# A two-layer hybrid backbone: modulation products as column strips on TensorE, and attention by pairs of heads in two row halves

## The chip, the cores and the metric

The kernel runs on one core of a Trainium2 chip. The metric is the time of one execution on the device, in microseconds (us). Engines are called TensorE (PE in the profile), VectorE (DVE), ScalarE (ACT), GpSimd (POOL) and SyncE (SP); SP and POOL only issue transfers here.

## What is computed

Two layers over 256 latent and 256 context tokens of width 1024, all in float32. Cut to what matters here:

```python
for layer in range(2):
    sh1, sc1, g1, sh2, sc2, g2 = split(silu(c) @ w_ada[layer] + b_ada[layer], 6)
    mod_c = split(silu(c_ctx) @ w_ada[layer][:, :n*D] + b_ada[layer][:n*D], n)      # n = 6, last layer 2
    xn = modulate(rmsnorm(h, norm1_g[layer]), sh1, sc1)                             # the context likewise
    bg, cg, hu, q, k, v = split(xn @ w_in[layer])       # 512, 512, 512, 512, 128, 128 columns
    q, k = rope(rmsnorm_64(q)), rope(rmsnorm_64(k))     # 8 query heads, 2 key heads of 64
    y_conv = bg * conv3(cg * hu)
    y_attn = attention(q, k, v, kc, vc, sink[layer])    # latent queries: window and all context keys
    h = h + g1 * (concat(rmsnorm(y_conv), rmsnorm(y_attn)) @ w_out[layer])
    h = h + g2 * ffn(modulate(rmsnorm(h, norm2_g[layer]), sh2, sc2))   # SwiGLU, then top 2 of 8 experts
```

In layer 0 the context tokens run through everything as well; in layer 1 they give keys and values only.

## The kernel before

Each large product is made of three passes (high and low halves of both operands, `product`, L306 to L308). A chunk is 256 columns of weights: SP loads it (`raw`, a ring of two), ACT writes its high half (`split_hi`, L273), DVE its low half (`split_lo`, L279), and PE runs 48 matmuls of 512 columns (256 in layer 1). The input projection has nine chunks. Chunk j+1 can be split once chunk j-1 has been multiplied. Between the chunks stand the steps of the query and key norms and of the rotation (`qk_pe`, `qk_act`, `qk_dve`): sums of squares (L609), a reciprocal on DVE (L636), the rotation (L602), the copies of keys to both row halves (L614, four matmuls, `kd`) and the turned values (L619).

**Modulation of layer 0.** Its groups are made in three phases. Phase 0 (SH1, SC1) is made before the first chunk on PE, as strips: `ada0_pe` (L396) multiplies a 128x32 stationary operand, which holds both conditioning vectors, with 512 columns, and four such matmuls write partitions 0, 32, 64 and 96 of one bank. Phase 1 (G1, SH2, SC2) is made on DVE during the input projection, and phase 2 (G2) during the output projection: POOL loads pieces of 128x1024 into a ring of two (`ada_load`), and DVE multiplies each with the conditioning scalars of both streams and adds (`ada_step`, L385 and L387, one instruction a stream and a piece). Then PE sums the partitions (`mod_rows`, L413), ACT copies a row, PE turns it (`mod_cols`, L430), DVE adds the bias (`mod_out`). `mod_rows(1)` stands in PE's queue after chunk 8 and ahead of attention.

**Attention.** A unit is one head and one block of 128 queries: 32 units in layer 0 (16 of latent queries with 512 keys, 16 of context queries with 256), 16 in layer 1. Each engine runs one loop over the units u, in its own order written out by hand. PE: scores of u (L678, into bank u%2, with a mask matmul L682 for latent queries), the turning of the probabilities of u-1 (L692), the product with the values of u-2 (L706). DVE: maximum (L746), its negative (L750), the denominator and reciprocal of u-1, every second copy of turned probabilities (L666), one step of the convolution for each unit (three in layer 1), and after these the norms. ACT: exponential (L723), the other copies (L729), the output copy (L735), the squares. The queries stand in `z` two heads to a tile, 64 partitions each. The keys in `kd` stand in two copies for each key head, each with zeros in the half that belongs to the other query head, so that one score is a product over all 128 partitions:

```python
last = pe.matmul(s, z[:, 12 + hd // 2, b * P:(b + 1) * P],
                 kd[:, hd // (HEADS // N_KV), hd % 2, k0 * P:k1 * P], start=True, stop=True)
```

The scores of u wait for the exponential of u-2, which frees their bank. The norm of the convolution and the output norms follow in the same loop (`own_norms_*`), and the output projection starts behind it.

Of the kernel before, what the change touches and what calls it, by code (L numbers as in the profile page):

```python
# [15 lines left out]
P = 128  # L16
# [46 lines left out]
C_BONES = C_DUP + 4 * P  # L63
# [11 lines left out]
def constant_table(np):  # L75
# [10 lines left out]
    for p in range(P):  # L86

        if p % 32 < 16:
            t[p + 16, C_ROT + p] = -1.0
        else:  # L90
            t[p - 16, C_ROT + p] = 1.0
        for g in range(2):

            t[HD * g + p % HD, C_DUP + (2 * g + p // HD) * P + p] = 1.0
# [28 lines left out]
def hybrid_backbone(nc, x, c, ctx, c_ctx, w_ada, b_ada, norm1_g, norm2_g, w_in, conv_w, q_norm_g, k_norm_g,  # L123
# [5 lines left out]
    with ExitStack() as stack:  # L129
# [42 lines left out]
        cs_wide, o2 = at("cs_wide", o2, [P, KT, 32])  # L172
# [22 lines left out]
        kd, o = at("kd", A, [P, 2, 2, TOK])  # L195
        vtok, o = at("vtok", o, [P, NBLK, P])
        acc_mix, rows_at = at("acc_mix", o, [P, 6, D])
        mod_row, _ = at("mod_row", rows_at, [16, TOK])
# [136 lines left out]
        def normed(layer, norm):  # L335
# [7 lines left out]
            dict(layer=0, groups=[G1, SH2, SC2], both=3),  # L343
            dict(layer=0, groups=[G2], both=1),
# [3 lines left out]
        ada_base = [0, 0]  # L348
        for ph in ADA[1:]:
            ada_base.append(ada_base[-1] + KT * len(ph["groups"]))  # L350
# [5 lines left out]
        def acc_at(phase, stream, gi):  # L356
            v = sums(phase).index((stream, gi))
            return acc_mix[:, v, :] if phase < 3 else acc[:, v + (6 if phase == 4 else 0), :]
# [12 lines left out]
        def ada_step(dve, phase, k0, i=0, gis=None):  # L371
            ph = ADA[phase]
            n = len(ph["groups"])
            for gi in gis or range(n):
                if k0 == 0 and gi == 0 and phase < 4:
                    dve.wait_ge(sem("mod_sum"), phase)
# [15 lines left out]
        def ada0_pe(pe, k):  # L392
            if k % 2 == 0:
                pe.wait_ge(sem(f"ada0_in{k // 2}"), 32)
# [3 lines left out]
            if k == KT - 1:  # L398
                last.then_inc(sem("mod_sum"), 1)

        def ada0_cols(pe):
            pe.wait_ge(sem("mod_row"), 1)
            for q in range(4):
                last = pe.transpose(ps[:, COL_BANK, q * P:(q + 1) * P], rows0[:, q * P:(q + 1) * P], ident)
# [13 lines left out]
        def mod_row_act(act, phase):  # L418
            act.wait_ge(sem("mod_sum"), phase + 1)
            if phase == 0:  # L420
                act.activation(rows0[:, :], ps[:, 0, :], ACT.Copy).then_inc(sem("mod_row"), 1)
                return
            n = 2 * len(sums(phase))
# [10 lines left out]
        def mod_out(dve, phase):  # L434
# [4 lines left out]
            for s in range(2):  # L439
# [5 lines left out]
                if phase == 0:  # L445
                    src = ps[:, COL_BANK, :].rearrange("p (q b s) -> p s b q", q=4, b=4)[:, s, :, :]
# [128 lines left out]
        ADA_AT = {0: (0,), 1: (1,), 2: (2,), 3: (3,), 5: (4,), 6: (5,), 7: (6,), 8: (7,)}  # L575
        KD_AT, VT_AT = 7, 8

        def qk_act(act, layer, c):
# [13 lines left out]
            if c == KD_AT:  # L592
                for i in range(4):
                    act.wait_ge(sem("kd_ps"), 4 * layer + i + 1)
                    act.activation(kd[:, i // 2, i % 2, :], ps[:, 4 + i, :], ACT.Copy).then_inc(sem("kd"), 1)

        def qk_pe(pe, layer, c):
            for i in QK_ROT.get(c, ()):
                pe.wait_ge(sem("qk_hat"), QK * layer + i + 1)
                if i >= 2:  # L600
                    pe.wait_ge(sem("qk_rs"), QK * layer + i - 1)
                pe.matmul(ps[:, 4 + i % 2, 0:SEQ], rot, z[:, 12 + i, 0:SEQ], start=True, stop=True).then_inc(  # L602
# [8 lines left out]
            if c == KD_AT:  # L611
                pe.wait_ge(sem("qk_done"), QK * layer + QK)
                for i in range(4):
                    pe.matmul(ps[:, 4 + i, :], const[:, C_DUP + i * P:C_DUP + (i + 1) * P], z[:, 16, :],  # L614
                              start=True, stop=True).then_inc(sem("kd_ps"), 1)
            if c == VT_AT:
                pe.wait_ge(sem("kd"), 4 * layer + 3)
# [23 lines left out]
        def qk_turn(dve, layer, j):  # L641
            lat = z[:, 12 + j, 0:SEQ]
            dve.wait_ge(sem("qk_rot"), QK * layer + j + 1)
            dve.tensor_tensor(tn[:, j % 2, :], ps[:, 4 + j % 2, 0:SEQ], sin, ALU.mult).then_inc(
# [15 lines left out]
        def pt_copy(eng, layer, v, out_of):  # L660
            k0, k1 = unit_keys(units(layer)[v][1])
            n = (k1 - k0) * P
            eng.wait_ge(sem(f"pt_ps{layer}"), v + 1)
            if v >= 2:
                eng.wait_ge(sem(f"o_ps{layer}"), v - 1)
            out_of(pt[:, v % 2, 0:n], ps[:, 2 + v % 2, 0:n]).then_inc(pt_sem(layer, v), 1)  # L666

        def att_pe(pe, layer):
            us = units(layer)
            pe.wait_ge(sem("kd"), 4 * layer + 4)  # L670
            for u in range(len(us) + AFTER):
                if u < len(us):
                    hd, b = us[u]
                    k0, k1 = unit_keys(b)
                    if u >= 2:
                        pe.wait_ge(sem(f"p{layer}"), u - 1)
                    s = ps[:, u % 2, 0:(k1 - k0) * P]
                    last = pe.matmul(s, z[:, 12 + hd // 2, b * P:(b + 1) * P],  # L678
                                     kd[:, hd // (HEADS // N_KV), hd % 2, k0 * P:k1 * P], start=True, stop=True)
                    if b < 2:  # L680
                        m = P * (1 - b)
                        last = pe.matmul(ps[:, u % 2, m:m + P], ident_b[:, :], mask_b[:, b, :], start=False,  # L682
                                         stop=True, skip_group_check=True)
                    last.then_inc(sem(f"s{layer}"), 1)
                if 1 <= u <= len(us):
                    v = u - 1
                    k0, k1 = unit_keys(us[v][1])
                    pe.wait_ge(sem(f"p{layer}"), v + 1)
# [5 lines left out]
                    last.then_inc(sem(f"pt_ps{layer}"), 1)  # L694
                if 2 <= u < len(us) + 2:
                    v = u - 2
# [6 lines left out]
                    if v >= 2:  # L703
                        pe.wait_ge(sem(f"o{layer}"), v - 1)
# [3 lines left out]
                    last.then_inc(sem(f"o_ps{layer}"), 1)  # L708
                if u == 2:
                    mod_cols(pe, 4 if layer else 1)  # L710
                own_norms_pe(pe, layer, u)

        def att_act(act, layer):
            us = units(layer)
            for u in range(len(us) + AFTER):
                if u < len(us):
# [4 lines left out]
                    if u >= 2:  # L721
                        act.wait_ge(sem(f"pt_ps{layer}"), u - 1)
# [1226 lines left out]
```

## Time and profile before

| what | us |
|---|---|
| three timed runs | 1322.51, 1322.93 (median), 1324.33 |
| the profiled execution | 1321.93 |
| its span, first to last instruction | 1320.2 |
| PE busy in the span | 1225.4 |
| input projection of layer 0, first chunk to first score | 45.1 to 195.1 |
| attention of layer 0 | 195.1 to 270.4 |
| attention of layer 1 | 799.6 to 847.0 |

### The profile page before, as it was taken

How to read it: one execution, taken by the hardware profiler on the slowest of the kernel's cores; microseconds unless marked ns; L12 is line 12 of the kernel's file. 1: busy time of each engine (PE TensorE's matmuls, PEld its weight loads, DVE VectorE, ACT ScalarE, POOL GpSimd, SP SyncE). 2: the span in 40 equal slices, each digit the busy share in tenths (PEclk: the TensorE clock that was granted, in tenths of full speed). 3: DMA queues.
4: the chain of work that ended last, by engine and by line, in shares of the span. 5: the costliest groups of instructions: out<-in, count | busy, mean ns of one | idle time of the engine just before them, and what ended most of it. 6: DMA issues, size and time to landing. Idle time of an engine off the chain costs nothing.

```text
span 1320.2 us, 15461 instructions
## 1 busy us (share of the span) xinstructions
PE 1225.4 (93%) x5832; PEld 983.5 (75%) x5832; DVE 918.6 (70%) x1026; ACT 598.8 (45%) x680; POOL 44.9 (3%) x88
## 2 busy tenths in 40 slices
PE   4787979899999999999998999889999999999997
PEld 2565737676788888588885886778888888888885
DVE  3679848776766663344445477667889889889996
ACT  3431216751422221122214445665776767667761
POOL 0010100000000000000000000000000000000000
PEclk9797989889999999999999899899999999999998
DMA  8553630034355554144351341075989989989980
GB/s 348 197 176 112 207 112 1 1 118 137 128 191 191 193 204 162 63 143 144 141 177 46 96 151 42 1 295 197 346 331 346 369 305 348 370 301 359 363 304 35
DMA packets 98999, 255.83 MB, mean 194 GB/s; under 512 B 6718, under 2 KB 56054, under 8 KB 97782
## 3 DMA queue, kind: packets, MB, share of 16 engines
q1 hardware_dynamic: 86080, 212.90, 45.0%
q0 software_dynamic: 11520, 41.95, 9.2%
q8 instruction: 39, 0.64, 0.2%
q10 hardware_dynamic: 1334, 0.13, 0.1%
q14 instruction: 26, 0.21, 0.1%
HBM read 253.90 MB, written 1.05 MB: 193 GB/s over the span
## 4 chain that ended last, share of the span: by engine, by line
PE 73%; DVE 14%; DMA 5%; ACT 4%; issue 3%; ACTq 0%; SPq 0%; DVEq 0%
PE ps L306 20%; PE ps L307 20%; PE ps L308 20%; DMA ada<-in_w_ada_dram 3%; DVE acc_mix L387 2%; DVE wl L279 2%; PE ps L706 2%; PE ps L678 2%; PE ps L413 2%; DVE rstd L636 2%; DMA raw<-in_w_in_dram 2%; DVE tmp L555 1%; PE ps L534 1%; DVE xl L560 1%; PE ps L1150 1%
## 5 line engine op out<-in xcount | busy, mean ns | idle before, releaser
L306 PE MATMUL ps<-xh,wh 128*128 128x512 f32 (+1 forms) x768 | 292.5, 381 | 34.8 <-DVE wl L279 20.1
L1134 DVE TENSOR_TENSOR mwl<-mraw,mwh 128x2816 fp32r<-128x2816 f32 (+1 forms) x96 | 294.6, 3087 | 33.6 <-ACT mwh L1127 33.5
L307 PE MATMUL ps<-xl,wh 128*128 128x512 f32 (+1 forms) x768 | 285.5, 372 | 0.0
L308 PE MATMUL ps<-xh,wl 128*128 128x512 f32 (+1 forms) x768 | 285.1, 371 | 0.0
L1127 ACT ACTIVATE mwh<-mraw 128x2816 fp32r<-128x2816 f32 (+1 forms) x96 | 245.9, 2561 | 73.3 <-PE ps L308 72.4
L279 DVE TENSOR_TENSOR wl<-raw,wh 128x2048 fp32r<-128x2048 f32 x59 | 135.1, 2291 | 147.4 <-ACT wh L273 147.3
L306 PEld LDWEIGHTS ps<-xh,wh 128*128 128x128 f32 x768 | 150.4, 196 | 68.2 <-issue 34.0
L307 PEld LDWEIGHTS ps<-xl,wh 128*128 128x128 f32 x768 | 150.7, 196 | 23.9 <-issue 1.2
L308 PEld LDWEIGHTS ps<-xh,wl 128*128 128x128 f32 x768 | 150.4, 196 | 23.8
L273 ACT ACTIVATE wh<-raw 128x2048 fp32r<-128x2048 f32 x59 | 112.6, 1908 | 111.2 <-PE ps L308 98.3
L306 PE MATMUL ps<-mwh,xg_h 128*128 128x512 f32 (+1 forms) x384 | 145.0, 378 | 2.1 <-DVE hg L1377 1.6
L308 PE MATMUL ps<-mwh,xg_l 128*128 128x512 f32 (+1 forms) x384 | 144.1, 375 | 0.0
L307 PE MATMUL ps<-mwl,xg_h 128*128 128x512 f32 (+1 forms) x384 | 143.6, 374 | 0.0
L387 DVE SCALAR_TENSOR_TENSOR acc_mix<-ada,cs,acc_mix 128x1024 f32<-128x1024 f32 x56 | 68.9, 1280 | 20.9 <-DMA ada<-in_w_ada_dram 20.5
L306 PEld LDWEIGHTS ps<-mwh,xg_h 128*128 128x128 f32 x384 | 72.2, 188 | 14.3 <-issue 1.9
L307 PEld LDWEIGHTS ps<-mwl,xg_h 128*128 128x128 f32 x384 | 72.2, 188 | 11.5
L308 PEld LDWEIGHTS ps<-mwh,xg_l 128*128 128x128 f32 x384 | 72.0, 188 | 10.5
L306 PE MATMUL ps<-mwh,ht_h 128*128 128x512 f32 x176 | 70.1, 399 | 3.2 <-DVE mwl L1134 3.2
L307 PE MATMUL ps<-mwl,ht_h 128*128 128x512 f32 x176 | 70.2, 399 | 0.0
L308 PE MATMUL ps<-mwh,ht_l 128*128 128x512 f32 x176 | 69.9, 397 | 0.0
L1735 ACT ACTIVATE z<-ps 128x1024 f32<-128x1024 f32 (+1 forms) x18 | 15.0, 834 | 119.2 <-PE ps L308 119.2
L387 DVE SCALAR_TENSOR_TENSOR acc<-ada,cs,acc 128x1024 f32<-128x1024 f32 x56 | 69.0, 1278 | 0.0
(221 smaller groups left out, 1591.5 us busy)
## 6 DMA issues: line engine op xcount, KB each, us to landing
mraw<-in_moe_w_dram SPq DMA_DIRECT2D x128, 704.0 KB, 6.4
ada<-in_w_ada_dram POOLq DMA_DIRECT2D x80, 512.0 KB, 4.7
raw<-in_ffn_w_dram SPq DMA_DIRECT2D x33, 1024.0 KB, 5.3
mraw<-in_moe_w_dram SPq DMA_DIRECT2D x24, 1024.0 KB, 6.2
mraw<-in_moe_w_dram SPq DMA_DIRECT2D x40, 512.0 KB, 7.3
raw<-in_w_in_dram SPq DMA_DIRECT2D x18, 1024.0 KB, 5.3
raw<-in_w_out_dram SPq DMA_DIRECT2D x8, 1024.0 KB, 5.7
ada_a<-in_w_ada_dram SPq DMA_DIRECT2D x4, 1024.0 KB, 8.2
```

Of the source, the lines that this page charges most:

```text
L273: act.activation(wh[:, s, :], raw[:, s, :], ACT.Copy).then_inc(sem("hi_done"), 1)
L279: dve.tensor_tensor(wl[:, s, :], raw[:, s, :], wh[:, s, :], ALU.subtract).then_inc(sem("lo_done"), 1)
L306: pe.matmul(out_ap, lh, rh, start=first, stop=False)
L307: pe.matmul(out_ap, lh, rl, start=False, stop=False)
L308: return pe.matmul(out_ap, ll, rh, start=False, stop=last)
L387: last = dve.scalar_tensor_tensor(a, ada[:, t % 2, :], scalar, a, ALU.mult, ALU.add)
L413: last = pe.matmul(ps[0:n, SUM_BANK, :], const[:, a:a + n], acc_at(phase, s, gi)[:, half * 512:(half + 1) * 512], start=v == 0 and half == ...
L636: dve.reciprocal(rstd[:, j % 2, 0:w], std[:, j % 2, 0:w]).then_inc(sem("qk_rcp"), 1)
L678: last = pe.matmul(s, z[:, 12 + hd // 2, b * P:(b + 1) * P], kd[:, hd // (HEADS // N_KV), hd % 2, k0 * P:k1 * P], start=True, stop=True)
L706: last = pe.matmul(ps[:, 4 + v % 2, 0:HD], pt[:, v % 2, i * P:(i + 1) * P], vtok[:, k0 + i, g * HD:(g + 1) * HD], start=i == 0, stop=i == ...
L1127: act.activation(mwh[:, c % 3, 0:n], mraw[:, m_slot(c), 0:n], ACT.Copy).then_inc(sem("mhi"), 1)
L1134: dve.tensor_tensor(mwl[:, m_slot(c), 0:n], mraw[:, m_slot(c), 0:n], mwh[:, c % 3, 0:n], ALU.subtract).then_inc(sem("mlo"), 1)
```

## The change

First, phases 1 and 2 of layer 0's modulation become (G1, SH2) and (SC2, G2), and both are made as strips on PE in the input projection: POOL loads 16 pieces of 128x2048 (1 MB each) into a ring of three, and after chunks 0 to 3 and 5 to 7 PE multiplies two or three of them. A phase ends with an ACT copy and four transposes, after chunks 4 and 8. `ada_step` and `mod_rows` of these phases are gone from DVE and PE. The strips take bank 5, so the rotation of layer 0 has bank 4 alone, and its second matmul waits for DVE to have read the first.

Second, attention goes by pairs of units. The two scores of a pair are products over 64 partitions each, rows 0 to 63 and rows 64 to 127, into two banks. The pair's scores wait until both exponentials of the pair before are done. PE turns the probabilities of the pair before and multiplies with the values of the pair before that, so these come up to two units later; the convolution's norms and the output norms move back by two units, and the loop is two units longer. `kd` needs one copy of each key head (two matmuls and two ACT copies for four). Several pairs of semaphores by layer become one with a running count.

```diff
+        STRIP_BANK = 5
+        STRIP_AT = {0: (1, 0, 2), 1: (1, 2, 4), 2: (1, 4, 6), 3: (1, 6, 8), 5: (2, 0, 3), 6: (2, 3, 6), 7: (2, 6, 8)}
+        def strip_load(pool, phase, k):
+            t = KT * (phase - 1) + k
+            if t >= 3:
+                pool.wait_ge(sem("strip_mm"), t - 1)
+            g = ADA[phase]["groups"][0]
+            pool.dma_start(strip_w[:, t % 3, :], w_ada[0][k * P:(k + 1) * P, g * D:(g + 2) * D]).then_inc(
+                sem(f"strip_w{t % 3}"), 16)
+        def strip_pe(pe, phase, k):
+            t = KT * (phase - 1) + k
+            pe.wait_ge(sem(f"strip_w{t % 3}"), 16 * (t // 3 + 1))
+            if k == 0:
+                pe.wait_ge(sem("mod_out"), phase)
+            for b in range(4):
+                last = pe.matmul(ps[32 * b:32 * b + 32, STRIP_BANK, :], cs_wide[:, k, :],
+                                 strip_w[:, t % 3, b * 512:(b + 1) * 512], start=k == 0, stop=k == KT - 1)
+            last.then_inc(sem("strip_mm"), 1)
...
             if c == KD_AT:
                 pe.wait_ge(sem("qk_done"), QK * layer + QK)
-                for i in range(4):
-                    pe.matmul(ps[:, 4 + i, :], const[:, C_DUP + i * P:C_DUP + (i + 1) * P], z[:, 16, :],
+                for i in range(2):
+                    pe.matmul(ps[:, 4 + 2 * i, :], const[:, C_DUP + i * P:C_DUP + (i + 1) * P], z[:, 16, :],
...
         def att_pe(pe, layer):
...
-                if u < len(us):
-                    hd, b = us[u]
+                if u < len(us) and u % 2 == 0:
+                    b = us[u][1]
                     k0, k1 = unit_keys(b)
                     if u >= 2:
-                        pe.wait_ge(sem(f"p{layer}"), u - 1)
+                        pe.wait_ge(sem("p"), NU * layer + u)
+                    for r in range(2):
+                        hd, rows = us[u + r][0], slice(r * HD, (r + 1) * HD)
+                        last = pe.matmul(ps[:, r, 0:(k1 - k0) * P], z[rows, 12 + hd // 2, b * P:(b + 1) * P],
+                                         kd[rows, hd // (HEADS // N_KV), k0 * P:k1 * P], start=True, stop=True)
...
-                if 1 <= u <= len(us):
-                    v = u - 1
+                for v in (u - 2, u - 1):
...
-                if 2 <= u < len(us) + 2:
-                    v = u - 2
+                for v in (u - 4, u - 3):
...
-                own_norms_pe(pe, layer, u)
+                own_norms_pe(pe, layer, u - 2)
...
                     split_lo(dve, n + j + 1)
-                    for k in ADA_AT.get(j, ()) if layer == 0 else ():
-                        ada_step(dve, 1, k)
                     qk_dve(dve, layer, j)
+                    if layer == 0 and j in (4, 8):
+                        mod_out(dve, j // 4)
```

## Rows read from the trace of the kernel before

**Rows 1.** The page, busy time: us, share, instructions.

```profile
PE 1225.4 (93%) x5832; PEld 983.5 (75%) x5832; DVE 918.6 (70%) x1026; ACT 598.8 (45%) x680; POOL 44.9 (3%) x88
```

**Rows 2.** Stretches: length, busy time (instructions) by engine, granted clock, DMA.

```profile
58.90:182.00 123.10, 103.49 (x417) 81.21 (x417) 98.20 (x82) 31.85 (x31) 12.14 (x23) 0.93 0.54 175
...
195.10:231.60 36.50, 35.55 (x226) 25.41 (x225) 30.34 (x88) 23.08 (x70) 0.00 (x0) 1.00 0.00 1
231.60:252.50 20.90, 19.97 (x117) 14.14 (x115) 14.83 (x60) 17.06 (x63) 0.00 (x0) 1.00 0.00 1
252.50:270.40 17.90, 12.47 (x57) 10.07 (x56) 15.68 (x44) 14.25 (x44) 0.00 (x0) 0.69 0.01 1
799.60:834.90 35.30, 33.56 (x203) 23.49 (x203) 26.66 (x83) 20.89 (x65) 0.00 (x0) 1.00 0.08 28
```

**Rows 3.** PE's waits, 38 to 200 us: total, times, longest.

```profile
PE ps L306 <- DVE wl L279: 13.2, 3, 8.0
```

**Rows 4.** DVE's groups of instructions, 58.9 to 182 us.

```profile
L387 DVE SCALAR_TENSOR_TENSOR acc_mix<-ada,cs,acc_mix 128x1024 f32<-128x1024 f32 x42 | 51.5, 1280 | 20.5 <-DMA ada<-in_w_ada_dram 20.5
```

**Rows 5.** PE's timeline, layer 0's input projection, without the chunks' matmuls: start, length.

```profile
149.27 0.59 PE L602 MATMUL ps<-z,const 128*128 128x256 f32 x2
160.62 3.60 PE L614 MATMUL ps<-z,const 128*128 128x512 f32 x8
174.97 0.60 PE L619 MATMUL ps<-const,z 128*128 128x128 f32 x4
...
182.01 13.20 PE L413 MATMUL ps<-acc_mix,const 128*12 128x512 f32 x24 [6.44 <-DVE acc_mix L387]
```

**Rows 6.** PE's timeline, the strips of phase 0 (two pieces a row).

```profile
29.65 1.92 PE L396 MATMUL ps<-ada_b,cs_wide 128*32 128x512 f32 x16 [0.18 <-DMA ada_b<-in_w_ada_dram]
34.66 3.24 PE L396 MATMUL ps<-ada_b,cs_wide 128*32 128x512 f32 x16 [3.09 <-DMA ada_b<-in_w_ada_dram]
```

**Rows 7.** PE's timeline, strips and full matmuls by turns, router of layer 1.

```profile
883.89 0.64 PE L956 MATMUL ps<-x,router_w 128*32 128x256 f32 x8
884.46 1.09 PE L935 MATMUL ps<-const,x 128*128 128x128 f32 x8
```

**Rows 8.** The page, transfers: count, size, us from issue to landing.

```profile
ada<-in_w_ada_dram POOLq DMA_DIRECT2D x80, 512.0 KB, 4.7
```

**Rows 9.** Timeline, attention of layer 0, latent queries, all engines.

```profile
197.40 0.69 ACT L723 ACTIVATE pm<-ps,negm 128x512 f32<-128x512 f32 x1 [0.27 <-DVE negm L750]
...
198.23 0.66 PE L692 MATMUL ps<-const,pm 128*128 128x128 f32 x4 [0.94 <-ACT pm L723]
...
204.03 1.08 PE L678 MATMUL ps<-kd,z 128*128 128x512 f32 x2
...
205.00 0.60 PE L692 MATMUL ps<-const,pm 128*128 128x128 f32 x4
205.20 0.69 DVE L746 TENSOR_REDUCE mx<-ps 128x1 f32<-128x512 f32 x1 [0.40 <-PE ps L682]
...
205.44 1.09 PE L706 MATMUL ps<-vtok,pt 128*128 128x64 f32 x8
...
207.54 0.69 DVE L746 TENSOR_REDUCE mx<-ps 128x1 f32<-128x512 f32 x1
...
208.27 0.21 DVE L750 TENSOR_SCALAR negm<-mx,nsink 128x1 f32<-128x1 f32 x1
...
208.52 0.69 ACT L723 ACTIVATE pm<-ps,negm 128x512 f32<-128x512 f32 x1 [1.17 <-DVE negm L750]
...
208.62 1.08 PE L678 MATMUL ps<-kd,z 128*128 128x512 f32 x2
208.66 0.67 DVE L781 TENSOR_TENSOR z<-z 128x512 f32<-128x512 f32 x1
```

**Rows 10.** Timeline, attention of layer 0, context queries.

```profile
240.11 0.65 PE L678 MATMUL ps<-kd,z 128*128 128x256 f32 x2
...
240.80 0.42 DVE L746 TENSOR_REDUCE mx<-ps 128x1 f32<-128x256 f32 x1 [0.38 <-PE ps L678]
```

More of the change, by code:

```diff
@@ L342, in hybrid_backbone @@
             dict(layer=0, groups=[SH1, SC1], both=2),
-            dict(layer=0, groups=[G1, SH2, SC2], both=3),
-            dict(layer=0, groups=[G2], both=1),
+            dict(layer=0, groups=[G1, SH2], both=2),
+            dict(layer=0, groups=[SC2, G2], both=2),
             dict(layer=1, groups=[SH1, SC1, G1, SH2], both=2),
@@ L707, in att_pe @@
                                          vtok[:, k0 + i, g * HD:(g + 1) * HD], start=i == 0, stop=i == k1 - k0 - 1)
-                    last.then_inc(sem(f"o_ps{layer}"), 1)
-                if u == 2:
-                    mod_cols(pe, 4 if layer else 1)
-                own_norms_pe(pe, layer, u)
+                    last.then_inc(sem("o_ps"), 1)
+                if u == 2 and layer:
+                    mod_cols(pe, 4)
+                own_norms_pe(pe, layer, u - 2)
         def att_act(act, layer):
@@ L778, in conv_step @@
             if step:
-                dve.wait_ge(sem(f"cv{layer}"), 5 * t + step)
+                dve.wait_ge(sem("cv"), 5 * CT * layer + 5 * t + step)
             if step == 0:
@@ L868, in block_pe @@
             else:
-                pe.wait_ge(sem("mod_out"), 5 if layer else 2)
+                pe.wait_ge(sem("mod_out"), 5 if layer else 3)
             for i in range(CT):
@@ L1618, in _ @@
                     qk_pe(pe, layer, j)
-                if layer == 0:
-                    pe.wait_ge(sem("kd"), 2)
-                    mod_rows(pe, 1)
+                    if layer == 0 and j in STRIP_AT:
+                        phase, k0, k1 = STRIP_AT[j]
+                        for k in range(k0, k1):
+                            strip_pe(pe, phase, k)
+                    if layer == 0 and j in (4, 8):
+                        strip_cols(pe, j // 4)
                 pe.wait_ge(sem(f"z{layer}"), IN_CH)
@@ L1635, in _ @@
                 if layer == 0:
-                    mod_rows(pe, 2)
                     for part, (c0, c1) in enumerate(PARTS):
@@ L1657, in _ @@
                         pair(0, True)
-                        mod_cols(pe, 2 + part)
+                        if part:
+                            mod_cols(pe, 3)
                         with pe.Fori(0, c1 - c0 - 1) as i:
@@ L1873, in _ @@
                         pair(0, n, c0)
-                        mod_out(dve, 2 + part)
+                        if part:
+                            mod_out(dve, 3)
                         with dve.Fori(0, c1 - c0 - 1) as i:
```

177 lines of the change are left out of this document (94 added, 83 removed).

## The prediction

> **What bounds the kernel now.** I read the page's busy times first: PE works in 93% of the span [rows 1]. An average hides the stages, so I cut the span at the stages' borders and read the busy times, the clock and the DMA share of each [rows 2], and then only in the stages that the change touches what PE waited for.
>
> Input projection of layer 0: from the end of chunk 0 (58.9) to 182.0 PE is busy 103.5 of 123.1 us, DVE 98.2 [rows 2]. What PE lacks is the low half of the next chunk, 13.2 us in three waits [rows 3]. DVE is late with it because of the modulation: 42 steps of 1.28 us, 51.5 us, and 20.5 us of waiting for their pieces [rows 4]. After chunk 8 PE waits another 6.44 us for the last step and then works 13.2 us on `mod_rows(1)` before the first score at 195.1 [rows 5]. Behind its waits PE also runs at the lower level for a while: the stage's mean granted clock is 0.93 [rows 2].
>
> Attention, latent queries of layer 0: PE is busy 35.6 of 36.5 us at clock 1.00 [rows 2], and two units take 208.62 - 204.03 = 4.59 us of PE, score after score [rows 9]. But DVE is busy 30.3 of the same 36.5 [rows 2]: it is close behind. Context queries look alike (20.0 of 20.9). The end of the stage (252.5 to 270.4) belongs to the norms: DVE is busy 15.7 of 17.9, PE 12.5 [rows 2].
>
> **The input projection after.** DVE loses the 42 steps and their six first ones: at most 98.2 - 51.5 = 46.7 us of work are left for eight chunks, under 6 a chunk of over 12. I therefore let PE set the pace at full clock, and sum its queue from 58.9:
> - A chunk: from the rotation at 149.27 to the key copies at 160.62 [rows 5] are 11.35 us, of which two records of 256 columns take some 0.25: 11.1. Eight make 88.8.
> - Norm, rotation, keys, values: eight records of 512 columns take 3.60 us [rows 5], so a 512-column float32 matmul is 0.9 and one of 256 columns 0.45. Five sums of squares, five rotations, two key copies (four before) and the turned values (0.45): 4.5 + 2.25 + 1.8 + 0.45 = 9.0.
> - Sixteen strip pieces: two take 1.92 us at the higher level [rows 6], so I take 0.9 each: 14.4. Going from strips to full matmuls and back costs something: eight router strip records of 256 columns should take a quarter of two 1.92 us rows, about 0.44, and take 884.46 - 883.89 = 0.57 [rows 7]: 0.13 a change and back, seven times: 0.9.
> - Two groups of four transposes: as at the values, 0.45 each: 0.9.
> - The rotation with one bank: the second matmul waits until DVE has read the first. No row shows this wait; it is no less than nothing and no more than an ACT or DVE step with a semaphore on both sides (0.83 from an exponential's start to PE's [rows 9]). Twice, 0.8 each: 1.6.
> - The ACT copies of the strips' sums lie two strips and a chunk ahead of their transposes, and `mod_out` lies beside chunk 5 and beside the first score: nothing.
>
> Sum: 88.8 + 9.0 + 14.4 + 0.9 + 0.9 + 1.6 = 115.6, first score at 174.5 instead of 195.1: **20.6 us less**. The 13.2 us of `mod_rows(1)` are thus paid back almost fully by the strips; the gain is DVE's waits and the slow stretches behind them. Moved DMAs: 16 pieces of 1.05 MB on POOL's queue and ten chunks of 1.05 MB on SP's in 38 to 161 us are 27 MB. The stage moved 175 GB/s at a DMA share of 0.54 [rows 2], so about 324 at a full one: 84 us of 123. The tightest place is chunk 6, whose three pieces can be requested only while the three of chunk 5 are used, 13 us before. Behind POOL's strips only the pieces of layer 1 are queued, needed after 345 us.
>
> Phase 2's steps on DVE lay beside the output projection, which PE bounds; `mod_rows(2)` lay beside the norm. Both are worth nothing. Gone in the feed-forward part is one `mod_cols`, 0.4.
>
> **Attention after.** PE's pair: a score with its mask is 205.00 - 204.03 = 0.97, a turning 0.44, the rest of 4.59 is two products with values, 0.88 each [rows 9]. If the row halves run side by side, one score of 0.9 goes: 3.7 us a pair. But the pair's scores now wait for both exponentials of the pair before, which are themselves made from the pair before's scores, so one chain closes on itself, each step from [rows 9]:
> - score start to maximum start, 205.20 - 204.03 = 1.17, and 0.13 for the change from half rows to the full-row mask [rows 7]: 1.30
> - maximum, negative, denominator and one convolution step up to the second maximum: from 207.54 to 208.66 + 0.67: 1.79
> - maximum to its negative 208.27 - 207.54 = 0.73, to the exponential 0.25, from the exponential's start to PE's 198.23 - 197.40 = 0.83
>
> Together 4.9 us a pair, against 4.59 now. Saved PE time disappears in the chain: eight pairs, **+2.5**. DVE's copy of turned probabilities lies beside exponential and score. Its floor is 30.3 / 8 = 3.8 a pair, PE's 3.8 with the change; these are the lower bound.
>
> Context queries: the score is 0.45 a unit, score to maximum 0.69, a maximum 0.42 [rows 10]. The chain without a convolution step is 0.82 + 0.9 + 0.46 + 0.25 + 0.62 = 3.05, with one 3.7; where the norm's two 0.9 us matmuls stand in PE's queue, 3.8. Now six pairs take 20.9, 3.5 each [rows 2]. Six of mean 3.6: +0.8. The end: the norms are two units later, so the last exponentials no longer wait behind the square root's table, but more DVE work lies after them; DVE is the bound on both sides. -0.5, between -2 and +2.
>
> Layer 1: seven pairs take 35.3, 5.04 each [rows 2]. Six units carry three convolution steps (half as wide), some 0.6 more in the chain: three pairs of 5.5, one of 5.1, and three without them at 4.3 to 4.7: 34.9, -0.4. Two key copies fewer on PE, 1.8, of which I take 1.5. Norms two units later: the table of the square root comes only after exponential 15, +0.9. Together -1.0.
>
> **Sum:** -20.6 + 2.5 + 0.8 - 0.5 - 1.0 - 0.4 = -19.2. From the profiled execution's 1321.93 that is 1302.7; this execution lies 1.0 under the median of the runs, so **1303 us** in their terms.
>
> **Rivals.**
> - *Attention goes by PE.* If the chain overlaps more than I count, a pair costs 3.8: 8 x (4.9 - 3.8) = 9 less in layer 0, about 2 in layer 1: 1292. For it: PE is what is full now. Against it: each step of the chain is read from a row. The Trainium skill (TensorEngine Tiling (Array Packing), Overview) gives up to 2 times for a contraction of 64; by that alone this rival's figure would come. The same page, under PSUM Bottleneck, warns that what empties PSUM may bound the work afterwards; the DVE rows agree.
> - *The row halves don't run side by side.* The trace has strips by columns alone: four start within one step [rows 6]. Then the chain has 0.9 more in 16 pairs and 0.45 in eight: +18, 1321, no change to speak of. If only one of the two records overlaps, half: 1312. The Trainium skill (TensorE: Matmul & The Clock Gate, Part 3) has row packing run concurrently, a measured 3.07 times for four tiles; no row here shows it.
> - *Strips come late.* Half-size pieces land after 4.7 us [rows 8]; were the 1 MB ones served one by one in 9.4, two need 18.8 in a chunk of 13, and three need 28 at chunk 6. Full price 30, with three in flight rather 10: 1313. The rate above speaks against it.
> - *Slower: the clock falls in attention.* Now PE's queue there is nearly full; with a chain it stands still for over 1 us in each pair. In the trace the lower level follows waits of 3 to 8 us, and one of 0.94 us [rows 9] left the clock at 1.00. Should it fall, strips show the price, 3.24 for 1.92 or up to double [rows 6]: 7.3 a pair in 16 pairs, where 4.59 and 5.04 stand now: +40, in place of my +2. Total about +19, 1341. It decides if over half of the pairs run so.
>
> **Chances.** Forecast 0.65 (1297 to 1309); attention by PE 0.12; halves not side by side 0.08, half so 0.03; late strips 0.08; clock 0.04. The range: 1293 to 1313 leaves out the one-by-one halves, the clock and the ends of two others. A difference of 0.2% (2.6 us) is about what a measurement of this kernel can tell. Faster 0.88, same 0.08, slower 0.04.
>
> **What would show it.** Right: first score at 173 to 176, nearly no PE waits for the low halves, clock near 1.00 from 60 us on; half-row scores starting in pairs; 4.7 to 5.0 us from pair to pair with PE idle ahead of the scores until an exponential. Wrong: waits of PE for the strips' pieces, above all after chunk 6; scores 0.9 apart in a pair; a granted clock under 0.9 in attention; a late out-projection because of the norms.

## The result, and the profile after

The changed kernel takes 1312.28 us (median of 7 runs, 1310.0 to 1317.75), the kernel before, run beside it, 1324.33 (7 runs, 1322.51 to 1326.47): a ratio of 0.9917, 95% interval 0.9894 to 0.9941. So it is 0.8% faster, 12 us, where 1.5%, 19 us, was forecast. Its runs lie further apart than those of before, and its profiled execution, 1317.75 us with a span of 1315.7, is the longest of them. A second profile of the same kernel is among the experiments.

The busy times, with the line that answers to [rows 1]:

```profile
PE 1210.5 (92%) x5920; PEld 977.2 (74%) x5920; DVE 849.0 (65%) x962; ACT 593.7 (45%) x674; POOL 36.1 (3%) x72
```

DVE has lost 69.6 us of work, PE only 14.9. The stages tell where it went. The stretches that answer to [rows 2]: input projection of layer 0, its attention (latent queries, context queries, end), latent queries of layer 1.

```profile
58.00:172.90 114.90, 113.48 (x549) 80.67 (x548) 45.66 (x37) 31.73 (x31) 7.89 (x15) 1.00 0.59 211
172.90:217.60 44.70, 35.21 (x202) 25.53 (x202) 30.77 (x90) 23.07 (x70) 0.00 (x0) 0.77 0.00 1
217.60:241.40 23.80, 20.03 (x124) 14.05 (x124) 15.27 (x59) 16.36 (x63) 0.00 (x0) 0.93 0.00 1
241.40:260.50 19.10, 11.80 (x66) 10.55 (x65) 15.19 (x42) 13.89 (x42) 0.00 (x0) 0.75 0.01 2
787.70:828.70 41.00, 29.78 (x180) 20.77 (x180) 27.63 (x83) 21.01 (x64) 0.00 (x0) 0.88 0.07 25
```

The input projection is what was forecast: PE busy 113.5 of 114.9 us at clock 1.00. The waits for low halves of [rows 3] are gone; of the change's own waits only that for the single rotation bank is there, 0.6 twice. PE's waits between 38 and 175 us, and from its timeline a pair of strip pieces and the second rotation (start, length, wait and releaser in brackets):

```profile
PE ps L632 <- DVE tn L674: 1.2, 2, 0.6
```

```profile
58.04 1.92 PE L418 MATMUL ps<-strip_w,cs_wide 128*32 128x512 f32 x16
...
114.50 0.67 PE L632 MATMUL ps<-z,const 128*128 128x256 f32 x2 [0.61 <-DVE tn L674]
```

In attention the latent queries of layer 0 take 44.7 us instead of 36.5, and those of layer 1 41.0 instead of 35.3, although two scores now cost PE the time of one. In layer 0 its records fill 35.2 us of the stretch, partly at half speed, where they filled 35.6 in [rows 2]. Two things come together. The first is a wait of the scores for the exponentials of the pair before. PE's waits in attention of layer 0, before and after (total, times, longest):

```profile
PE ps L692 <- ACT pm L723: 4.8, 5, 3.1
```

```profile
PE ps L709 <- ACT pm L758: 17.9, 12, 4.6
```

One round of it at full clock, from the timeline of all engines. It answers to [rows 9]:

```profile
202.99 1.13 PE L709 MATMUL ps<-kd,z 64*128 64x512 f32 x4 [0.94 <-ACT pm L758]
...
204.06 0.28 PE L716 MATMUL ps<-mask_b,ident_b 128*128 128x128 bf16 x2
...
204.32 0.69 DVE L781 TENSOR_REDUCE mx<-ps 128x1 f32<-128x512 f32 x1 [0.73 <-PE ps L716]
...
205.06 1.90 PE L741 MATMUL ps<-vtok,pt 128*128 128x64 f32 x16
...
206.03 0.68 DVE L781 TENSOR_REDUCE mx<-ps 128x1 f32<-128x512 f32 x1
...
206.75 0.21 DVE L785 TENSOR_SCALAR negm<-mx,nsink 128x1 f32<-128x1 f32 x1
...
207.00 0.69 ACT L758 ACTIVATE pm<-ps,negm 128x512 f32<-128x512 f32 x1
...
207.83 1.13 PE L709 MATMUL ps<-kd,z 64*128 64x512 f32 x4 [0.88 <-ACT pm L758]
```

Four score records take the time of two: both halves are done in 1.07 us. Then come the first maximum after 1.33, the second after 1.71, its negative after 0.72, the exponential after 0.25 and the next scores after 0.83: 4.84 us, each term within 0.1 of the forecast's.

The second is the clock. The wait that stands ahead of the first slow pair, and the same score instructions as above in the pair that starts at 190.84:

```profile
177.59 2.08 PE L709 MATMUL ps<-kd,z 64*128 64x512 f32 x4 [3.31 <-ACT pm L758]
...
190.84 2.08 PE L709 MATMUL ps<-kd,z 64*128 64x512 f32 x4
192.86 0.39 PE L716 MATMUL ps<-mask_b,ident_b 128*128 128x128 bf16 x2
```

From 175.8 to 196.3 us PE runs at the lower of its two levels (1.2 GHz), and the pairs that start in it take 5.90, 7.35 and 7.26 us from score to score, where the others take 4.65 to 4.90. Then the clock is back at 1.00 with waits of 0.7 to 0.9 us a pair. The Trainium skill (TensorE: Matmul & The Clock Gate, Part 1) states that "the default state is throttled, and activity releases the throttle"; the rows agree so far: the level fell in PE's 3.3 us of standing still and rose again while PE was at work.

The stages of the profiled executions, in us, each from its first matmul to that of the next stage:

| stage | before | after | after, again | strips alone | pairs alone | gaps filled | two score pairs |
|---|---|---|---|---|---|---|---|
| input projection of layer 0 | 150.0 | 128.2 | 128.4 | 130.0 | 150.5 | 128.4 | 128.3 |
| attention of layer 0 | 75.2 | 87.5 | 87.6 | 74.4 | 86.8 | 80.9 | 70.5 |
| input projection of layer 1 | 78.1 | 76.3 | 76.3 | 78.1 | 77.4 | 76.3 | 76.3 |
| attention of layer 1 | 47.4 | 56.0 | 53.4 | 48.6 | 54.2 | 51.9 | 49.3 |

### The profile page after: what moved, and what is told of

The parts are those of the page before. It is cut to its first block, busy times and chain, and to the rows that moved or that the text cites. A ratio compares the mean times of both kernels' runs of the same rounds, so it can differ in the third digit from the quotient of the medians.

```text
span 1315.7 us, 15504 instructions
## 1 busy us (share of the span) xinstructions
PE 1210.5 (92%) x5920; PEld 977.2 (74%) x5920; DVE 849.0 (65%) x962; ACT 593.7 (45%) x674; POOL 36.1 (3%) x72
## 3 DMA queue, kind: packets, MB, share of 16 engines
HBM read 253.77 MB, written 1.05 MB: 194 GB/s over the span
## 4 chain that ended last, share of the span: by engine, by line
PE 81%; DVE 10%; ACT 4%; DMA 2%; issue 1%; ACTq 0%; SPq 0%; DVEq 0%
PE ps L307 23%; PE ps L309 23%; PE ps L308 23%; PE ps L709 2%; DMA raw<-in_w_in_dram 2%; PE ps L1185 1%; DVE mx L781 1%; PE ps L561 1%; PE ps L418 1%; DVE tmp L582 1%; PE ps L741 1%; DVE wl L280 1%; ACT pm L758 1%; DVE xl L587 1%; DVE mwl L1169 1%
## 5 line engine op out<-in xcount | busy, mean ns | idle before, releaser
L307 PE MATMUL ps<-xh,wh 128*128 128x512 f32 (+1 forms) x768 | 288.9, 376 | 24.8 <-DVE xl L587 16.3
L307 PE MATMUL ps<-hid_h,wh 128*128 128x512 f32 x176 | 68.5, 389 | 0.0
```

The source lines that it names most:

```text
L307: pe.matmul(out_ap, lh, rh, start=first, stop=False)
```

## Experiments

Ten edited kernels ran, and the changed kernel once more, in three groups (`e1` to `e4`, `e5` to `e8`, `e9` to `e11`); the kernel before ran with each group (1323.34, 1323.45 and 1321.13 us), and the ratios are to it.

**One half of the change at a time.** `e1_strips` has the strips and the attention of before, `e2_pairs` the pairs and the modulation of before.

```diff
-                if u < len(us) and u % 2 == 0:
+                if u < len(us):
...
-                        last = pe.matmul(ps[:, r, 0:(k1 - k0) * P], z[rows, 12 + hd // 2, b * P:(b + 1) * P],
+                    last = pe.matmul(s, z[:, 12 + hd // 2, b * P:(b + 1) * P],
```

```diff
-                    if layer == 0 and j in STRIP_AT:
-                        phase, k0, k1 = STRIP_AT[j]
-                        for k in range(k0, k1):
-                            strip_pe(pe, phase, k)
...
+                    for k in ADA_AT.get(j, ()) if layer == 0 else ():
+                        ada_step(dve, 1, k)
```

> Only the first half of the change: strip products in the input projection; attention unit by unit over 128 rows with four key copies, as before. If the loss lies in the attention part, the first score of layer 0 comes at about 174.5 (four key copies cost 1.8 more than in the changed kernel), both attention stages last as before (75.2 and 47.4 us), and the kernel is 20 to 22 us faster than before, about 1303. If instead attention is slowed by starting earlier or by the strips (their transfers, their place in PE's queue), its stage stays near the changed kernel's 87.5 us here too, and the gain is about 12.

> Only the second half: attention by pairs of heads in two row halves, with the modulation on DVE as before. If pairs cost what the profile after shows, 12.3 us in layer 0 and 8.6 in layer 1 less 1.8 for the key copies, it is 10 to 19 us slower than before, with a spread between runs. If pairs are harmless by themselves, it is within 2 us of before.

Measured: strips alone 1300.66 us, ratio 0.9834 (0.9821 to 0.9848), 22.7 us faster. Pairs alone 1336.44 us, ratio 1.0097 (1.0082 to 1.0111), 13 slower. So the strips gave all of the gain, a little more than was expected of them, and the pairs took half of it or more away: the changed kernel gained 12.0 us when it was first run and 6.8 in `e5_after_again`, so the pairs cost 11 to 16. The latent queries of strips alone, in layer 0 and in layer 1, are those of [rows 2] and not those of the changed kernel:

```profile
174.90:211.20 36.30, 35.35 (x222) 25.22 (x222) 30.68 (x90) 22.80 (x69) 0.00 (x0) 1.00 0.00 1
778.70:814.00 35.30, 33.60 (x203) 23.52 (x204) 26.75 (x83) 20.92 (x64) 0.00 (x0) 1.00 0.08 29
```

**The clock.** `e3_fill` puts matmuls into the gaps behind each pair's scores, turnings and products, `e4_fill_start` only behind those of the first two pairs of each layer. They compute nothing that is needed.

```diff
+                for _ in range(FILL[layer].get(u, 0)):
+                    pe.matmul(ps[:, NORM_BANK, 0:SEQ], ident, cos, start=True, stop=True)
...
+        FILL = ({0: 7, 2: 6, 4: 2, 6: 2, 8: 2, 10: 2, 12: 2, 14: 2, 16: 2, 18: 2, 20: 1, 22: 1}, {0: 7, 2: 6, 4: 3, 6: 2, 8: 1, 10: 1})
```

In `e4_fill_start` the last line is `FILL = ({0: 7, 2: 6}, {0: 7, 2: 6})`.

> The changed kernel with extra matmuls of 256 columns, whose results nobody reads, in PE's queue where it waits for exponentials: seven behind the first pair's scores, six behind the second's, one to three in later pairs. They add nothing that is needed. If the clock is the cause (the lower level while PE waits), the granted clock in layer 0's attention rises from 0.82 to about 0.95, pairs take 4.9 throughout, and the kernel is 6 to 9 us faster than the changed one. If the chain and the late norms alone are the cause, nothing is gained, or up to 3 us lost where the extra work stands in the way.

> The changed kernel with extra matmuls behind the first two pairs' scores only, in both layers. If the first long wait of PE (3.5 us for the first exponential) is what brings the lower level, this gives as much as filling all the gaps, 6 to 9 us. If the gaps of each later pair bring it, the level falls a little later and most of the loss stays: 0 to 3 us.

Measured: 1309.95 us (ratio 0.9895, 0.9881 to 0.991) and 1310.64 (0.9911, 0.9897 to 0.9924). Each gains less than 3 us on the changed kernel's 1312.28 (ratio 0.9917) and 6 to 7 on the 1316.68 of its second series, so the times of the whole kernel alone don't settle the 6 to 9 us that were expected. The stages do. The stretches of `e3_fill` that answer to the second, third and fifth of the changed kernel's:

```profile
173.20:211.90 38.70, 38.32 (x251) 28.37 (x251) 30.64 (x90) 22.84 (x69) 0.00 (x0) 1.00 0.01 1
211.90:235.10 23.20, 21.19 (x139) 15.09 (x138) 15.45 (x60) 16.52 (x63) 0.00 (x0) 1.00 0.00 1
...
781.30:818.60 37.30, 34.17 (x220) 25.04 (x220) 27.57 (x83) 20.93 (x64) 0.00 (x0) 1.00 0.08 28
```

With the clock held at 1.00 the eight latent pairs take 38.7 us, each 4.65 to 4.90, as the chain says. Attention is 6.7 us shorter than in the changed kernel in layer 0 (87.5 to 80.9) and 4.0 in layer 1 (56.0 to 51.9): that is the price of the lower level between these two executions. It is shown by the same instructions at either level; extra work on PE made the stage shorter. But the changed kernel's profile is of its slowest run, 5.5 us above its median. If all of that is clock, some 5 us of the 10.7 are left in the median run; this is an estimate, and the medians of the two kernels say 2.3 for the first series and 6.7 for the second. The two executions themselves differ by 7.8 us, since what follows attention in layer 1, which nothing here touches, took 2.5 us more in that of `e3_fill`.

`e4_fill_start` shows that the level also falls without the long first wait. All latent pairs of its layer 0 take 4.65 to 4.90 us, but it falls at 226.4 us among the context queries, behind waits none of which was over 1.6 us, and once in layer 1 (796.4 to 810.1 us), where the longest was 1.7 and two pairs take 7.3 us each. From its timeline, context queries, and its stretch of layer 1:

```profile
221.99 0.70 PE L709 MATMUL ps<-kd,z 64*128 64x256 f32 x4 [1.04 <-ACT pm L760]
...
225.68 0.70 PE L709 MATMUL ps<-kd,z 64*128 64x256 f32 x4 [1.56 <-ACT pm L760]
226.31 1.07 PE L726 MATMUL ps<-const,pm 128*128 128x128 f32 x4
```

```profile
780.00:822.30 42.30, 37.16 (x208) 27.57 (x208) 27.72 (x83) 21.23 (x64) 0.00 (x0) 0.84 0.07 23
```

**The same kernel again.** `e5_after_again` has no edit.

> The changed kernel once more, on the chip of the next three. If the clock makes its spread, the time lies between 1310 and 1318 again, and the profile has the lower level in attention at other pairs than the first one: pairs of 4.9 us at the higher level and of 6 to 7.5 at the lower one.

Measured: 1316.68 us (8 runs, 1312.16 to 1320.84), ratio 0.9954 (0.9938 to 0.997). The highest run lies 2.8 us above what was expected, and the lower level did not come at other pairs in layer 0: it lasted from 176.0 to 196.5 us and took the same three pairs (5.90, 7.35, 7.32 us). In layer 1 it took two pairs instead of three, and attention was 2.6 us shorter. How long it lasts does differ: `e9_early_norm` below has the same attention in layer 0, and there it was 10.3 us (177.4 to 187.7) instead of 20.5. Over the two groups the changed kernel lies between 1310.0 and 1320.84, which is 10.8 us, and the kernel before, beside it, between 1321.37 and 1326.47. The mean granted clock of each run goes with its time: 0.969 in the three runs from 1310.0 to 1310.7 us, 0.958 in the two at 1320.7 and 1320.8, 0.964 to 0.967 in the ten others. That the clock makes most of the spread is likely; where in the kernel it fell is known for the profiled runs alone.

**Row halves and order apart.** `e6_pair_full_rows` keeps the order by pairs but makes scores over 128 rows from four key copies; `e7_unit_half_rows` keeps the order by units of before but makes each score over 64 rows.

```diff
-                        last = pe.matmul(ps[:, r, 0:(k1 - k0) * P], z[rows, 12 + hd // 2, b * P:(b + 1) * P],
-                                         kd[rows, hd // (HEADS // N_KV), k0 * P:k1 * P], start=True, stop=True)
+                        last = pe.matmul(ps[:, r, 0:(k1 - k0) * P], z[:, 12 + hd // 2, b * P:(b + 1) * P],
+                                         kd[:, hd // (HEADS // N_KV), r, k0 * P:k1 * P], start=True, stop=True)
```

```diff
+                    rows = slice(u % 2 * HD, (u % 2 + 1) * HD)
+                    last = pe.matmul(s, z[rows, 12 + hd // 2, b * P:(b + 1) * P],
+                                     kd[rows, hd // (HEADS // N_KV), k0 * P:k1 * P], start=True, stop=True)
```

> The changed kernel, but each score of a pair a product over 128 rows with the other head's half as zeros (four key copies again); order and waits are those by pairs. If the row halves bring what they save and the pairs' chain is what costs, the chain grows by one score: 5.6 to 5.8 us a pair of latent queries instead of 4.9, some 15 us more than the changed kernel at the same clock, less where the fuller PE keeps its clock: 1318 to 1326. If the half rows themselves are what costs (changes between half and full rows), it is as fast as the changed kernel or faster.

> The strips, and attention unit by unit in the order of before, but each score over 64 rows with two key copies. The two halves are never side by side. If a half-row product costs no more than a full one and changes are cheap (0.13 us a change and back), the key copies save 3.6 us and 48 changes cost up to 6: 1299 to 1304. If half rows cost more by themselves (passes started 0.53 us apart in the profiles, against 0.43), add 0.1 for each of 48 scores: up to 1307.

Measured: 1326.81 us, ratio 1.0018 (1.0008 to 1.0027), which is 10.1 more than the changed kernel beside it and 0.8 above the expected range, and 1304.91 us, 0.986 (0.9846 to 0.9874), in the range that was given for half rows that cost more by themselves. PE's scores and the masks behind them, `e6`, then `e7`, then one score over all rows in strips alone:

```profile
204.32 1.98 PE L710 MATMUL ps<-kd,z 128*128 128x512 f32 x4 [0.94 <-ACT pm L759]
206.14 0.28 PE L717 MATMUL ps<-mask_b,ident_b 128*128 128x128 bf16 x2
```

```profile
203.52 1.12 PE L709 MATMUL ps<-kd,z 64*128 64x512 f32 x2
204.57 0.23 PE L713 MATMUL ps<-mask_b,ident_b 128*128 128x128 bf16 x1
```

```profile
192.45 1.08 PE L709 MATMUL ps<-kd,z 128*128 128x512 f32 x2
193.37 0.22 PE L713 MATMUL ps<-mask_b,ident_b 128*128 128x128 bf16 x1
```

Two scores over all rows take 1.82 us to the mask, two over half rows 1.07 in the changed kernel, one over half rows alone 1.05. So the halves do run side by side, and they save 0.75 us a pair: the pairs of `e6` take 5.44 to 5.65 us at the higher level, those of the changed kernel 4.83 to 4.90. The Trainium skill (TensorE: Matmul & The Clock Gate, Part 3) lets row tiles run concurrently; the trace agrees, with the two halves' records starting 0.01 us apart. Half rows without pairs only cost: 0.13 us from a score to its mask (1.05 against 0.92 with full rows in strips alone), and 5.00 us for two units of latent queries against 4.59. Attention of layer 0 takes 80.1 us against 74.4; 2.9 of the difference lie in the latent queries, and behind them more of the stage ran at the lower level (16 us of it against 9). That the order by units is no slower in itself is seen in strips alone. It is the order by pairs on one pair of banks that costs, and the halves give part of it back.

**Two pairs of score banks.** `e8_two_score_pairs` gives every second pair of scores banks 6 and 7 (up to unit 23 in layer 0, unit 9 in layer 1), so that scores wait for the exponentials of the pair before the last.

```diff
+        def second(layer, u):
+            return u // 2 % 2 == 1 and u < (10 if layer else 24)
+        def score(layer, u, n, r=None):
+            r = u % 2 if r is None else r
+            return ps[:, (6 if second(layer, u) else 0) + r, 0:n]
...
-                    if u >= 2:
-                        pe.wait_ge(sem("p"), NU * layer + u)
+                    before = [q for q in range(0, u, 2) if second(layer, q) == second(layer, u)]
+                    if before:
+                        pe.wait_ge(sem("p"), NU * layer + before[-1] + 2)
```

> The changed kernel with a second pair of score banks (6 and 7) for every other pair, in layer 0 up to unit 23 and in layer 1 up to unit 9: the scores of a pair no longer wait for the exponentials of the pair before. If the closed chain is what costs, latent pairs of layer 0 fall from 4.9 to about 4.2 us (DVE's work), the clock stays high there, layer 0's stage falls from 81 (without lower level) to about 74 and the kernel to 1298 to 1304. If the late turning and late norms cost the time, the pairs stay at 4.9 or the stage stays over 79.

Measured: 1294.4 us, ratio 0.9782 (0.9769 to 0.9795), 3.6 us under the expected range. It beats both kernels and strips alone. Its latent queries, layer 0 and layer 1, and two score rows of PE:

```profile
172.70:207.00 34.30, 31.62 (x228) 22.95 (x228) 32.17 (x98) 24.29 (x75) 0.00 (x0) 1.00 0.01 1
...
770.40:804.70 34.30, 27.48 (x180) 18.80 (x180) 27.08 (x83) 20.92 (x64) 0.00 (x0) 0.95 0.09 29
```

```profile
187.08 1.13 PE L719 MATMUL ps<-kd,z 64*128 64x512 f32 x4
...
190.97 1.13 PE L719 MATMUL ps<-kd,z 64*128 64x512 f32 x4
```

In layer 0 the waits of the latent queries' scores for exponentials are gone, a pair costs 3.9 to 4.1 us (one of them 5.1), and DVE is busy 32.2 of 34.3 us: it is now the bound, near the floor of 3.8 that the prediction worked out. Attention of layer 0 takes 70.5 us, where 74 was expected, and 10.4 less than with the gaps filled, with the clock at 1.00 until the last pairs in both. Both have the late turnings and the late norms, so it is the closed chain that costs this; the fillers themselves held two context pairs of `e3_fill` up by some 0.5 us. The clock stays at 1.00 until 230.2 us, through the latent queries and all context pairs but the last. In layer 1 the gain is smaller: its pairs still take 5.0 to 6.3 us.

**The late norms.** In the changed kernel's layer 1, ScalarE loads the square root's table right behind the last exponential (832.57), ahead of the copy of turned probabilities that the last products with values wait for:

```profile
832.57 0.69 ACT L758 ACTIVATE pm<-ps,negm 128x512 f32<-128x512 f32 x1
...
833.75 1.28 ACT L861 ACT_TABLE_LOAD   x1
...
835.05 0.47 ACT L861 ACTIVATE std<-ps,const 128x256 f32<-128x256 f32 x1
...
835.60 0.59 ACT L764 ACTIVATE pt<-ps 128x512 f32<-128x512 f32 x1
```

`e9_early_norm` puts layer 1's norm of the convolution back to its old units; `e10_two_pairs_early` is the kernel with two pairs of banks with the same edit.

```diff
-            return u + -5 * CT // conv_rate(layer)
+            return u + -5 * CT // conv_rate(layer) + 2 * layer
```

> The changed kernel with one part of it undone: in layer 1 the norm of the convolution and what follows it stand at the units where they stood before, two units earlier. In the profile of the changed kernel the square root's table and the root itself (1.28 and 0.47 us on ScalarE) lie between the last exponential and the copy of turned probabilities that the last products with values wait for, and the stretch from the last pair's scores to the output projection is 14.90 us against 12.17 before. Theory: these late norms cost it; the stretch falls to 12.2 to 13.0, attention of layer 1 by 2 to 2.5 us, the kernel to 1311 to 1315. Rival: the end is set by the closed chain and the last pair's own products with values, and moving the norms early only puts their table load ahead of the last exponentials: the stretch or the last pairs before it grow by as much, and attention of layer 1 stays within 1 us of 53.4 to 56.0.

> The kernel with two pairs of score banks, with the same part undone (layer 1's norm of the convolution two units earlier). Theory of the late norms: attention of layer 1 falls from 49.3 to 47 to 47.5, the kernel from 1294.4 to about 1292. Rival (the end is set by other work): 1294 to 1295.

Measured: 1308.87 us, ratio 0.9911 (0.9895 to 0.9927), and 1290.03 us, ratio 0.976 (0.9746 to 0.9775), the fastest kernel of the study. In `e9` the stretch from the last scores to the output projection is 12.1 us (14.9 in the changed kernel, 12.2 before). Attention of layer 1 takes 51.7 us, 1.7 to 4.2 less than in the two profiles of the changed kernel. The stretch came out 0.1 below what the first theory expected of it, the kernel 2 us below. The table load now lies ahead of exponential 14, whose scores are only being made at 822.01:

```profile
822.37 1.28 ACT L861 ACT_TABLE_LOAD   x1
...
824.33 1.28 ACT L758 ACT_TABLE_LOAD   x1
825.63 0.69 ACT L758 ACTIVATE pm<-ps,negm 128x512 f32<-128x512 f32 x1
```

The ratio alone would not settle it, since its interval overlaps that of the changed kernel's first series; the stretch does. With two pairs of banks attention of layer 1 went from 49.3 to 48.3 us, where 47 to 47.5 was expected, at a lower clock in its latent queries (0.81, 0.95 without the edit), and the kernel came out 2 us under the 1292 that was expected. The two ran in different groups, and their ratios to the kernel before have intervals that overlap.

**Filling what is left.** `e11_two_pairs_filled` adds to `e10` matmuls whose results nothing uses: seven behind the first scores of each layer, nine among the last context pairs of layer 0.

```diff
+        FILL = ({0: 7, 24: 2, 26: 2, 28: 5}, {0: 7})
```

> The same kernel as the one with two pairs of score banks and the early norm of layer 1, with matmuls that compute nothing needed in TensorE's idle time: seven behind the first pair's scores in each layer, and nine among the last context pairs of layer 0. Theory: what is left of the lower level in attention follows these idle times; layer 0's stretch at the end loses it (the lower level from 230 to 247 goes: 2 to 3 us) and layer 1's second and third pair fall from 6.3 to about 4.5 (3 us): 1287 to 1290. Rival: the clock falls later instead, at other idle times, or the matmuls hold up the chain: 1291 to 1294, as without them.

Measured: 1292.69 us, ratio 0.9779 (0.9765 to 0.9792), 2.7 more than `e10`: the rival. The two intervals overlap a little, so what is shown is that the fillers gained nothing. In layer 0 the first ones stand ahead of the second pair's scores, which no longer wait for any exponential and started 1.3 us after the first pair's in `e10`:

```profile
174.32 3.24 PE L757 MATMUL ps<-const 128*128 128x256 f32 x14
177.49 1.13 PE L719 MATMUL ps<-kd,z 64*128 64x512 f32 x4
```

The eight latent pairs took 35.7 us instead of 34.4. The context queries up to the last pair's scores ran at clock 1.00 and still took 25.5 us instead of 23.8, since the fillers there stand ahead of the norm's matmuls. Filling can pay only where PE would stand still anyway.

## Why the prediction was wrong, and where it was right

It forecast 1303 us and 19.2 us of gain; 12.0 came when the change was first run and 6.8 in the second series. The first time, 1312.28, lay at the edge of the range (1293 to 1313) and outside the 1297 to 1309 of the forecast itself, and the second, 1316.68, outside both. What was missing was lost in attention. The table has the prediction's terms beside two profiled executions, the changed kernel's and that of `e3_fill`, in us against that of the kernel before. The changed kernel's profile is of its slowest run, only 4.2 us under the kernel before, so its column shows more loss than the median run has.

| step | forecast | after | clock held |
|---|---|---|---|
| first score of layer 0 | -20.6 | -22.2 | -21.9 |
| latent pairs, layer 0 | +2.5 | +8.2 | +2.2 |
| context pairs, layer 0 | +0.8 | +3.0 | +2.2 |
| end of attention, layer 0 | -0.5 | +1.2 | +1.2 |
| pairs, layer 1 | -0.4 | +5.8 | +2.1 |
| late norms, layer 1 | +0.9 | +2.7 | +2.4 |
| key copies, layer 1 | -1.5 | -1.8 | -1.8 |
| feed-forward, layer 0 | -0.4 | -0.3 | -0.3 |
| behind attention, layer 1 | none | -1.1 | +1.4 |

- *Input projection: right.* 174.5 was forecast, 172.94 came. PE's queue from chunk 0 on took 114.9 us, where the sum had 115.6, and chunk 0 ended 0.9 earlier. Pieces of 1 MB landed in 7.0 us (median) with three in flight, and no strip waited. The rival of late strips did not occur.
- *Halves side by side: right,* and the price of changing between half and full rows nearly so (0.13 taken, 0.13 up to the mask and 0.2 a unit in all in `e7`). It was worked out from a slightly wrong share: a quarter of the 1.92 us row of strips is 0.48, not 0.44, which would have given 0.09.
- *The closed chain of latent pairs: right in size, at full clock.* 4.9 us forecast, 4.83 to 4.90 measured. The Trainium skill (TensorEngine Tiling (Array Packing), PSUM Bottleneck) warns that what empties PSUM may bound the work instead. The trace of `e8` agrees: there DVE, which reads the maxima from PSUM among its other steps, is busy 32.2 of 34.3 us. The closed chain is another thing, since in it no engine is full (in the latent queries of `e4_fill_start`, at clock 1.00, PE is busy 33.0 and DVE 30.7 of 38.6 us).
- *The step that failed is the clock.* The prediction took clock 1.00 through attention and held the fall as a rival with a chance of 0.04. Its own sign against itself came, a granted clock under 0.9 in attention: 0.77 and 0.88 in the latent queries of the two layers. It argued from a single wait of 0.94 us that left the level alone; here nearly every pair has such a wait, and the first one is 3.3 us long. That first wait could have been foreseen from the change: the first pair has no turnings and no products with values of an earlier pair behind its scores. The rival's mechanism is what happened, but not in half of the pairs: three of the eight latent pairs and one of the context pairs in layer 0, two or three pairs in layer 1. Its price was 6.7 + 4.0 = 10.7 us in the profiled execution, and 2 to 5 in the median run of the first series by the estimate above, where the rival had about 38 more than the forecast and the forecast nothing.
- *The second step that failed is the size of some terms of attention.* With the clock held it still costs 10.2 us more than before (5.6 in layer 0, 4.6 in layer 1), where 3.3 were forecast. That is another 6.9 us, and by the same estimate the larger part of the miss in the median run of the first series. In layer 1 one pair with three steps of the convolution in DVE's queue takes 6.0 us instead of 5.5, and the last two of the seven pairs take 5.0 and 5.7, where 4.3 to 4.7 stood. In the last of them a square of the norm, which waits for the norm's matmuls, is queued on ScalarE ahead of an exponential whose maximum has been ready for over a microsecond; the prediction had such work only in the context queries, and there such a pair takes 4.3 us instead of 3.8:

```profile
826.19 0.21 DVE L785 TENSOR_SCALAR negm<-mx,nsink 128x1 f32<-128x1 f32 x1
...
827.58 0.42 ACT L857 ACTIVATE tmp<-z 128x256 f32<-128x256 f32 x1 [0.58 <-PE ps L891]
827.90 0.67 ACT L758 ACTIVATE pm<-ps,negm 128x512 f32<-128x512 f32 x1
```

- *The end of layer 0 has the wrong sign.* The forecast said that the last exponentials would no longer wait behind the square root's table. The table load moved from between exponentials 26 and 27 to between 28 and 29, and now the last pair's scores wait for both:

```profile
244.11 1.28 ACT L861 ACT_TABLE_LOAD   x1
...
246.29 1.28 ACT L758 ACT_TABLE_LOAD   x1
247.59 0.47 ACT L758 ACTIVATE pm<-ps,negm 128x256 f32<-128x256 f32 x1
...
248.20 1.23 PE L709 MATMUL ps<-kd,z 64*128 64x256 f32 x4 [4.65 <-ACT pm L758]
```

- *Late norms of layer 1* cost 2.4 to 2.7 us, not 0.9; in `e9` this loss is gone.

What stays open: why the level falls at these pairs and not at others with the same waits, how much of the median run's loss is clock, and what makes the difference between the two series of the changed kernel (1312.28 and 1316.68 us). A second pair of banks without the half rows was not tried.

## What to carry to other kernels

When scores wait for the exponentials made from the scores just before, saved TensorE time turns into standing still, and a second set of banks is worth more than the faster product: here 18 to 22 us, where the side-by-side halves gave 10 (`e6` against the changed kernel). Price such idle time twice, once as a wait and once as a clock that may fall for the work behind it, and count the waits of the whole stage and the first one above all, not a single sample. A step moved later by a fixed number of units must be followed into each engine's queue, with its table loads.

## What the runs showed of the hardware

- PE stood still about 0.9 us in most pairs of 4.9 us. The granted clock fell to 0.50 in some such stretches (`e4_fill_start` at 226.4 and 796.4 us) and stayed at 1.00 in others (the changed kernel, 198 to 217 us). With fillers in the gaps it stayed at 1.00 over 38.7 and 37.3 us (`e3_fill`).
- A float32 score over half the rows is no cheaper than one over all rows (1.05 and 0.92 us to the mask, the change included); two of them on different rows, back to back, cost 1.07, and two over all rows 1.82.
- A load of ScalarE's table took 1.28 us, and the square root between two exponentials needs two of them (244.11 and 246.29 us in the changed kernel).
